# Query projections moved behind the sub-key products, and 512 columns at three places of a dense product

## The diff under test

In the order of steps, the projection of a half head comes directly behind a sub-key product, and the first half of a head is projected one half head earlier than before. VectorE's subtraction for the second half comes after "cand". In three places, the first four blocks of a run of "u" steps are multiplied on 512 columns instead of 448; the last 64 are not read.

```diff
-    def u(n):
+    def u(n, wide=0):
         nonlocal s
+        whole.update(range(s, s + wide))
         for _ in range(min(n, 1024 - s)):
...
     out.append(("sk", 0, 1))
+    out.append(("pq", 1, 0))
...
         for c in range(2):
-            if h < 7:
-                out.append(("pq", h + 1, c))
             out.append(("top", h, c, bs))
-            if h < 7:
-                out.append(("lo", h + 1, c))
+            if h < 7 and c == 0:
+                out.append(("lo", h + 1, 0))
             u((8 + 8 * c if h < 7 else 16) if h else 8)
         for c, step in enumerate(("cand", "best")):
             out.append((step, h, bs))
             if h < 7:
                 out.append(("sk", h + 1, c))
-            u((16 if h < 7 and c == 0 else 8) if h else 8 * c)
+                if h + c < 7:
+                    out.append(("pq", h + 1 + c, 1 - c))
+                if c == 0:
+                    u(8 if h else 0)
+                    out.append(("lo", h + 1, 1))
+            u((8 if h else 8 * c), 4 if h == 6 and c else 0)
...
                 out.append(("store", 0, part))
-                u(8)
+                u(8, 0 if part else 4)
     out.append(("put", 31))
     for part in range(4):
         out.append(("store", 1, part))
-        u(8)
+        u(8, 0 if part else 4)
...
-                        linear(ju, bank[i % 2], Hdh, Hdl, h2, ("u", i), (k,), n=TD)
+                        if step[1] in whole:
+                            linear(ju, bank[i % 2], Hh, Hl, h2, ("u", i), (k,))
+                        else:
+                            linear(ju, bank[i % 2], Hdh, Hdl, h2, ("u", i), (k,), n=TD)
```

More of the change, by code:

```diff
@@ L71, in unit_order @@
     u += [("w_out", m, 1024) for m in range(8)]
-    for step in peer_order():
+    for step in peer_order()[0]:
         if step[0] == "pq":
@@ L225, in peer_order @@
 def peer_order():
-    out, s = [], 0
-    def u(n):
+    out, whole, s = [], set(), 0
+    def u(n, wide=0):
         nonlocal s
+        whole.update(range(s, s + wide))
         for _ in range(min(n, 1024 - s)):
@@ L292, in peer_order @@
     u(1024)
-    return out
+    return out, whole
 IN2 = (0, 1, 2, 3, 10, 11)
@@ L680, in build @@
         attention = attention_order()
-        choice = peer_order()
+        choice, whole = peer_order()
         mixing, mixbank = mixer_order()
```

## The computation

```python
def peer_ffn(h, w_q, sub_keys, u_tab, v_tab):           # per block of 128 tokens, hb
    q = (hb @ w_q).reshape(PEER_BLOCK, PEER_HEADS, 2, PEER_HALF)           # 8 heads, 2 halves of 128
    sc = jnp.einsum('thcd,hcnd->thcn', q, sub_keys).astype(jnp.float32)    # 128 sub-keys per half
    s1, i1 = lax.top_k(sc[:, :, 0], PEER_TOPK)                             # 16
    s2, i2 = lax.top_k(sc[:, :, 1], PEER_TOPK)
    cand_s = (s1[..., :, None] + s2[..., None, :]).reshape(...)
    cand_i = (i1[..., :, None] * PEER_N_KEYS + i2[..., None, :]).reshape(...)
    top_s, pos = lax.top_k(cand_s, PEER_TOPK)
    idx = jnp.take_along_axis(cand_i, pos, axis=-1)
    g = jax.nn.softmax(top_s, axis=-1)
    act = jax.nn.gelu(jnp.einsum('thkd,td->thk', u_tab[idx], hb))
    return jnp.einsum('thk,thkd->td', (g * act), v_tab[idx])
```

## Where the time went without the edit

| what | value |
|---|---|
| time, median of 3 runs (lowest, highest) | 2967.39 us (2961.52, 2967.43) |
| profiled execution: its own time, its span | 2965.4 us, 2963.3 us |
| busy TensorE, VectorE, ScalarE, GpSimd | 2910.5, 1909.2, 1151.8, 842.5 us |
| mean granted TensorE clock over the span | 0.996 |
| window 850 to 900 us: busy TensorE, VectorE, GpSimd | 49.84, 42.18, 42.38 of 50 us |
| window 1250 to 1300 us: busy TensorE, VectorE, GpSimd | 50.00, 11.03, 42.08 of 50 us |

### Profiler output for the unedited kernel

The page is one execution under the profiler, slowest core; times in us unless marked ns, Lnnn a source line. Parts: engine busy times, 40 slices in busy tenths (PEclk is TensorE's granted clock), DMA queues, the critical chain, the costliest instruction groups (busy, mean ns, idle before and its releaser), DMA issues.

```text
span 2963.3 us, 35559 instructions
## 1 busy us (share of the span) xinstructions
PE 2910.5 (98%) x13947; PEld 2495.4 (84%) x13947; DVE 1909.2 (64%) x3257; ACT 1151.8 (39%) x1704; POOL 842.5 (28%) x521
## 2 busy tenths in 40 slices
PE   8999999999999999999999999999999999899999
PEld 6877777789889999998999999998888877688887
DVE  6664666578888895426878788865434577644443
ACT  5674565443333334433233223323222256632221
POOL 0000000128788888882332233321000300210000
PEclk9999999999999999999999999999999999999999
DMA  4325564436656676799988899842232321133222
GB/s 140 114 90 214 199 224 166 133 103 138 139 122 139 153 159 141 173 250 321 339 308 309 287 319 322 298 160 98 92 102 93 111 92 50 50 100 100 92 93 71
DMA packets 240807, 489.28 MB, mean 165 GB/s; under 512 B 97664, under 2 KB 149440, under 8 KB 240128
## 3 DMA queue, kind: packets, MB, share of 16 engines
q1 hardware_dynamic: 175680, 417.87, 43.0%
q0 software_dynamic: 64960, 69.14, 10.2%
HBM read 443.18 MB, written 77.23 MB: 176 GB/s over the span
## 4 chain that ended last, share of the span: by engine, by line
PE 80%; DVE 12%; ACT 4%; POOL 2%; issue 2%; DMA 1%; SPq 0%; POOLq 0%
PE pb L719 25%; PE pb L721 25%; PE pb L720 25%; DVE whl L1750 2%; POOL gd L2408 2%; ACT scr L1276 1%; DVE ST L1758 1%; DVE S L1750 1%; ACT whl L1279 1%; DVE su L1999 1%; DVE ST L2000 1%; DVE scr L1750 1%; DVE su L2002 1%; PE pb L1014 1%; DVE ST L1750 1%
## 5 line engine op out<-in xcount | busy, mean ns | idle before, releaser
L719 PE MATMUL pb<-H,whl 128*128 128x512 f32 (+1 forms) x2400 | 940.0, 392 | 6.4 <-DVE whl L1750 2.3
L721 PE MATMUL pb<-H,whl 128*128 128x512 f32 (+1 forms) x2400 | 911.8, 380 | 0.0
L720 PE MATMUL pb<-H,whl 128*128 128x512 f32 (+1 forms) x2400 | 911.2, 380 | 0.0
L1750 DVE TENSOR_TENSOR whl<-raw,whl 128x1024 fp32r<-128x1024 f32 (+5 forms) x554 | 652.5, 1192 | 252.7 <-ACT whl L1279 251.4
L1279 ACT ACTIVATE whl<-raw 128x1024 fp32r<-128x1024 f32 (+5 forms) x554 | 544.6, 1003 | 356.4 <-PE pb L721 355.2
L719 PE MATMUL pb<-S,whl 128*128 128x448 f32 (+2 forms) x1732 | 654.0, 378 | 13.9 <-DVE S L1750 6.1
L720 PE MATMUL pb<-S,whl 128*128 128x448 f32 (+2 forms) x1732 | 649.2, 375 | 0.0
L721 PE MATMUL pb<-S,whl 128*128 128x448 f32 (+2 forms) x1732 | 648.8, 375 | 0.0
L719 PEld LDWEIGHTS pb<-H,whl 128*128 128x128 f32 x2400 | 451.4, 188 | 84.0 <-issue 9.5
L720 PEld LDWEIGHTS pb<-H,whl 128*128 128x128 f32 x2400 | 451.4, 188 | 72.9 <-issue 6.0
L721 PEld LDWEIGHTS pb<-H,whl 128*128 128x128 f32 x2400 | 450.6, 188 | 72.3
(11 more groups left out here) (226 smaller groups left out, 2516.7 us busy)
## 6 DMA issues: line engine op xcount, KB each, us to landing
raw<-in_pu SPq DMA_DIRECT2D x128, 512.0 KB, 4.4
raw<-in_pv SPq DMA_DIRECT2D x128, 512.0 KB, 6.2
raw<-in_w_in SPq DMA_DIRECT2D x72, 512.0 KB, 3.7
ad<-scr SPq DMA_DIRECT2D x128, 224.0 KB, 4.5
GA<-gd SPq DMA_DIRECT2D x60, 448.0 KB, 4.2
GA<-ad SPq DMA_DIRECT2D x60, 448.0 KB, 5.5
raw<-in_wg SPq DMA_DIRECT2D x44, 512.0 KB, 3.7
raw<-in_wu SPq DMA_DIRECT2D x44, 512.0 KB, 4.2
```

What stands on the lines that cost most here:

```text
L719: e.matmul(o, lh, h, start=start, stop=False, skip_group_check=True)
L720: e.matmul(o, lh, l, start=False, stop=False, skip_group_check=True)
L721: return e.matmul(o, ll, h, start=False, stop=stop, skip_group_check=True)
L1750: return e.tensor_tensor(o, x, y, op)
```

## Measured

Change in run time: +0.25%.

| | median (lowest to highest, runs) | ratio to before, 95% interval |
|---|---|---|
| before | 2967.39 us (2961.52 to 2970.21, 9) | |
| changed | 2973.43 us (2971.32 to 2978.68, 9) | 1.0025 [1.0016, 1.0034] |

A forecast was written before the change was run, and what follows sets the result against it. TensorE was taken to bind from about 618 to 1340 us; about 2 us of waits gained, 0.9 us of columns added, the gain lost at a join set by GpSimd's lists: likeliest +0.6 us, 2968.0 us, range 2961 to 2973.5 us.

The forecast's parts named there:

- Behind the sub-key product TensorE now meets a projection whose weights were split earlier: TensorE, about 618 to 1340 us: the move can remove its waits there, with slow restarts about 2 us gained.
- small waits: TensorE's tiny waits, about 618 to 1340 us, which the change can remove; with about 0.1 us restart each, about 2 us.
- the sign: Whole kernel: between -1 and +3 us, likeliest +0.6 us, called no change; TensorE alone would gain about 1 us.
- the seven that were counted: TensorE's waits for the low part of a weight unit, one behind each head's first sub-key product, 1.2 us in sum.
- The sum: Whole kernel: TensorE's gain ending in a wait at the join, between -1 and +3 us, likeliest +0.6 us, 2968.0 us.
- 0 to 3 us later: VectorE, partly tied to TensorE by the ring of five weight units, may be this late; estimate 2 us.
- The time of that second list sets the join: GpSimd's second-head list leads through a 9.74 us row gather to TensorE's restart at 1339 us; TensorE's gain ends waiting there.
- 0.1 us of slow restart: TensorE: slow restart counted with each removable wait, inside the gain of about 2 us.
- 0.9 us for the 512 columns: TensorE: 12 dense blocks of three products on 512 instead of 448 columns add 36 x 0.025 = 0.9 us.
- its way to slower: Strongest slower case: 5.4 us delays lists and passes the join with 0.9 us, 2973.7 us; slower by over 0.2%: chance 0.14.
- the 5.4 us of the earlier projection: TensorE: one projection more, 24 x 0.23 us, stands ahead of GpSimd's second list.
- sixteen: The prediction's count of projections that the change moves against sub-key products and dense blocks.

## Afterwards

### Why the prediction was wrong

The main cause of the 6.0 us is that TensorE starves twice in the first heads, for 3.58 and 3.38 us, and works at half clock for some products after each. This can be followed in the traces at dense units (128 rows of the expert table each, numbered from 0) up to which both orders have done the same projections. How late TensorE is there, in us against the kernel before, counted from the first unit's result:

| new order in | unit 11 | unit 20 | unit 29 | unit 56 | unit 84 |
|---|---|---|---|---|---|
| all heads (the change) | 4.8 | 9.4 | 8.9 | 8.6 | 7.1 |
| all but the first head | 0.0 | 5.7 | 5.1 | 4.9 | 3.5 |
| the first head alone | 6.4 | 6.2 | 6.0 | 6.5 | 6.4 |
| the third head and later | 0.0 | -0.4 | 5.3 | 5.0 | 3.6 |

In the changed kernel the first wait lies ahead of unit 11 and the second between units 11 and 20, and the lateness arises there, with about 4.8 and 4.5 us, and shrinks afterwards; in the other three there is one wait (3.80, 3.58 and 3.81 us), and TensorE becomes late by more than half a microsecond only where that one stands. In time, the three with one wait took 1.0019, 1.0016 and 1.0008 of the kernel before, the change 1.0025 [1.0016, 1.0034]; their intervals overlap with the change's, so it is the traces that place the cause.

- **"Behind the sub-key product TensorE now meets a projection whose weights were split earlier", a gain of 2 us from small waits that would go.** This step failed, and with it the sign. The ring of five weight units lets VectorE split the unit of a second half's projection only at the dense step behind its second search. Its timeline shows the query's low part, a small split, the four parts of the second search, and only then the split that the projection at 723.44 us waits for:
```profile
713.95 0.69 DVE L1758 TENSOR_TENSOR S<-pb,S 128x512 fp32r<-128x512 f32 x1
714.55 0.28 DVE L1758 TENSOR_TENSOR whl<-raw,whl 128x128 fp32r<-128x128 f32 x1
714.75 0.29 DVE L2006 MAX8 sm<-pb 128x8 f32<-128x128 f32 x1
...
722.16 2.36 DVE L1758 TENSOR_TENSOR whl<-raw,whl 128x1024 fp32r<-128x1024 f32 x2
```
In the old order that projection stood two dense units earlier, ahead of the second search, and its 5.4 us gave VectorE time for the search; moved behind, it brings TensorE 5.4 us sooner to the place where it needs the split, and TensorE waits there once. With the new order begun in the second head the wait comes in the second head (3.80 us), begun in the third, in the third (3.81 us). The small waits did not go either. Of the seven that were counted, six stand behind sub-key products, with 0.15 to 0.18 us each; in the changed kernel five such waits are left beside the long one, with 0.16 to 0.49 us. One head of the kernel before, then one of the changed kernel:
```profile
836.77 0.44 PE L719 MATMUL pb<-H,whl 128*128 128x448 f32 x1 [0.16 <-DVE whl L1750]
```
```profile
840.93 0.50 PE L724 MATMUL pb<-H,whl 128*128 128x512 f32 x1 [0.41 <-DVE whl L1758]
```
 What TensorE does win back between units 20 and 84, 2.2 us, fits the pace of the dense products: behind 512-column products they start 202.7 ns apart, behind 128-column sub-key products about 207 ns, and the change puts 512 columns behind the sub-key products (the last section).
- **All heads taken to be alike.** The sum makes no difference between the heads. In the first one, only four of the nine dense units stand in the stretch where the order changes, and there the second half's projection and its sub-key product stand with no dense block between them: TensorE waits 3.58 us while ScalarE copies, ScalarE and VectorE split, and VectorE subtracts. Eight blocks moved into that hole took its wait away, and the next wait grew from 3.38 to 7.00 us (1.0027): in this stretch VectorE has more to do than TensorE has filling.
- **VectorE "0 to 3 us later", by estimate 2 us.** Mis-sized: the list that it hands to GpSimd came 13.0 us later. Part of it shows in ScalarE and VectorE. The projection moved ahead of the picks holds ScalarE, which has to copy its result before it may split the next weights. ScalarE's timeline, then VectorE's:
```profile
694.49 0.60 ACT L1287 ACTIVATE S<-pb 128x512 fp32r<-128x512 f32 x1 [9.76 <-PE pb L726]
694.98 2.00 ACT L1287 ACTIVATE whl<-raw 128x1024 fp32r<-128x1024 f32 x2
```
```profile
696.07 1.23 DVE L1758 TENSOR_TENSOR whl<-raw,whl 128x1024 fp32r<-128x1024 f32 x1 [6.69 <-ACT whl L1287]
```
 VectorE stands idle for 6.69 us between the two waits. But this does not make the second wait: with the first head back in the old order, VectorE's timeline marks no idle time from 677 us to the split that TensorE waits for, and the wait of 3.80 us comes all the same. That split:
```profile
717.38 2.36 DVE L1759 TENSOR_TENSOR whl<-raw,whl 128x1024 fp32r<-128x1024 f32 x2
```
 What the idle 6.69 us cost is not shown. The Trainium skill, page "TensorE: Matmul & The Clock Gate", in its lines on engine queue depths, calls ScalarE and VectorE strict FIFO; ScalarE's rows agree, the split at 694.98 us standing behind a copy that had waited 9.76 us.
- **"The time of that second list sets the join"**: GpSimd's scatters of the second head decide when TensorE can go on behind the row gather. This is not the main path. The list came 13.0 us later, not the estimated 2, and the join 8.9 us later. But with eight scatters (15 us of GpSimd's work) left out, the waits at the join were gone and only 2.4 us came back (1.0019 against 1.0025, the intervals overlapping), because TensorE was late by itself; and with the new order from the third head on, the list was on time and TensorE still 3.6 us late.
- **The term too small: what a wait costs behind it.** The sum gave each wait its idle time and 0.1 us of slow restart. At 724 to 726 us the clock was granted at 0.50, and products of 512 columns went 0.43 us apart instead of 0.23; the ten from 723.44 to 727.42 us took 1.7 us more than at full clock. With the new order in the first head alone, half clock lasted longer and the wait of 3.58 us cost another 3.3 us. The same page of the Trainium skill, in Part 1, gives the clock as 1.2 GHz cold and 2.4 GHz warm; the row of 0.50 agrees.
- **0.9 us for the 512 columns.** Not borne out: without them the kernel was not faster (1.0035 against 1.0025, the intervals overlapping), and the trace shows the dense blocks behind them 1.0 us quicker.
- **Luck in the number.** The 2973.43 us lie just inside the stated range of 2961 to 2973.5 us and beside the 2973.7 us of its way to slower, in which the 5.4 us of the earlier projection pass through GpSimd's lists and the join. That is chance: the time arose in TensorE's own waits, which the sum had going away. Two counts were off without effect on this: fourteen projections move, not sixteen, and 24 x 0.23 us is 5.5 us.

What stays open is how the time divides exactly among waits, clock and join: the half clock lasted for different times in different executions, and no run has the new order without any long wait. The costs of 0.0016 and 0.0019 for one wait each add up to more than the whole change's 0.0025; with intervals of 0.0009 to either side that is no contradiction, and whether something absorbs the rest is not shown.

### What to carry to other kernels

Moving filler work past a producer's long step leaves that step uncovered: before such a move, find for each unit at which step of the list its preparation is done, and do so for the irregular first rounds, not only for a steady one. An in-order helper that must first take over a result holds back everything listed behind it, so a product moved earlier on one engine can make the next engine wait. An idle spell of TensorE of 3.4 to 3.8 us cost another 1.7 to 3.3 us here through the clock. Where intervals of the whole time overlap, lateness taken at points where both orders have done the same work still shows where the time arises.

### What the runs showed of the hardware that was not expected

Dense products on 448 columns have two paces at full granted clock. In the kernel before, 335 of them from 1022.4 us on start 206.8 ns apart in the mean (worked out from the timeline); in the changed kernel, 323 of them behind the 512 columns of 1031.9 us start 202.7 ns apart; without the 512 columns the same stretch is at 206.8 ns again. The mean durations in the groups by shape, first of the kernel before (1030 to 1080 us), then of the changed one (1040 to 1090 us), columns as instructions, shape, count, busy us, mean ns, idle:
```profile
L721 PE MATMUL pb<-H,whl 128*128 128x448 f32 x82 | 30.2, 368 | 0.0
```
```profile
L726 PE MATMUL pb<-H,whl 128*128 128x448 f32 x83 | 30.3, 365 | 0.0
```
So a few wider products change the pace of the narrower ones behind them, by 4.1 x 323 = 1.3 us here, against some 0.3 us that they cost; TensorE's progress between units 64 and 76 agrees, 1.0 us better than without them. At the third place it is the same (202.6 ns over some 300 products, 207.0 in the kernel before, 207.8 without the 512 columns); at the second it is not clear (202.7, 207.4 and 203.4 ns). The projections, 512 columns wide, do it too: in the kernel before, 96 products behind the sub-key product ahead of 731.4 us start 207.2 ns apart, and in the changed kernel 168 behind the projection ahead of 747.2 us start 202.7 ns apart. Why a width has this effect no run here tells.
